# A fifth place for expert weights in a two-layer diffusion MoE kernel, with two buffers of gathered rows in place of four

### Which function is being tuned?

```python
h2 = modulate(rmsnorm(x, g_ffn[l]), sh2, sc2)      # h * (1 + scale) + shift
idx, w = route(h2, w_router, router_bias)          # 8 of 64 experts for each token
# for each expert e, over the rows of the tokens that chose it:
a = h2[rows] @ w_gate[e]                           # 1024 -> 256
b = h2[rows] @ w_up[e]                             # 1024 -> 256
y = (silu(a) * b) @ w_down[e]                      # 256 -> 1024
x = x + gt2 * (segment_sum(y * w) + shared(h2))    # back to the tokens
...
return rmsnorm(x, g_final)
```

### What was edited?

A fifth slot for an expert is made of two places: gate and up lie in the columns of `mods` that hold the shift and scale of the second norm, and down lies where the third and fourth buffer of gathered rows were. `x_g` has two buffers, so the gather of unit i+2 waits until unit i is flipped (before: the gather of unit i+4). The units of both layers are the same as before; only their notation changes (the branch for four experts in three units is not used). A table of slots replaces `(n + 3) % 4`: an expert takes the slot whose last unit comes first, and the fifth expert, n = 4, waits for no other expert. Loads by the routed order wait for `h2_ready` as well, since the norm reads the columns. The gain of the final norm goes to other columns, and its load is issued later.

```diff
+SLOTS = 5
+FIRST_SLOTS = (3, 0, 1, 2, 4)
+EXTRA_SLOT = 3
+GATHERED = 2
...
-        x_g = view(A, 4096, 4, D)
+        x_g = view(A, 2048, 2, D)
...
         def slot_gu(s):
+            if s == 4:
+                return mods[:, :, 0:2, :].rearrange("p g a (b f) -> p g (a b) f", f=FE)
             return ring[:, s * SLOT:s * SLOT + GU_W].rearrange("p (g k f) -> p g k f", g=2, k=DK)
         def slot_dn(s):
+            if s == 4:
+                return view(A + 2048, 2048, 2, D)
             return ring[:, s * SLOT + GU_W:(s + 1) * SLOT].rearrange("p (j n) -> p j n", j=2)
...
                     for n in fresh(l, i):
                         if n >= FIXED:
-                            sp.wait_ge(S["d_filled"], unit[n - 4] + 1)
+                            if earlier[n] is not None:
+                                sp.wait_ge(S["d_filled"], last[earlier[n]] + 1)
                             load_down(n, experts[n])
                 sp.wait_ge(S["order_ready"], 1)
+                sp.wait_ge(S["h2_ready"], nt)
                 for i in range(n_units):
                     for n in fresh(l, i):
                         if n >= FIXED:
                             experts[n] = expert_at(n)
-                            sp.wait_ge(S["gu_filled"], unit[n - 4] + 1)
+                            if earlier[n] is not None:
+                                sp.wait_ge(S["gu_filled"], last[earlier[n]] + 1)
                             load_gate_up(n, experts[n])
...
-                sp.wait_ge(S["d_filled"], unit[EXPERTS - 3] + 1)
+                sp.wait_ge(S["d_filled"], last[holder[0]] + 1)
                 load_w_in(sp, l + 1, 0, 5)
-                sp.wait_ge(S["gu_filled"], unit[EXPERTS - 2] + 1)
+                sp.wait_ge(S["gu_filled"], last[holder[1]] + 1)
                 load_w_in(sp, l + 1, 5, DK)
...
-                    pool.dma_start(mods[:, 1, 0, :], a["g_final"].partition_broadcast(P)).then_inc(S["last_gain_in"], 16)
...
+                if l == DEPTH - 1:
+                    pool.dma_start(mods[:, 1, 2, :], a["g_final"].partition_broadcast(P)).then_inc(S["last_gain_in"], 16)
-                for i in range(AHEAD):
+                for i in range(GATHERED):
                     pool.wait_ge(S["idx_ready"], i + 1)
-                    gather(i % 4, i).then_inc(S["gathered"][i % 4], 16)
+                    gather(i, i).then_inc(S["gathered"][i], 16)
                 for i in range(n_units):
-                    if i + AHEAD < n_units:
-                        pool.wait_ge(S["idx_ready"], i + AHEAD + 1)
+                    if i + GATHERED < n_units:
+                        pool.wait_ge(S["idx_ready"], i + GATHERED + 1)
                         pool.wait_ge(S["xt_filled"], i + 1)
-                        gather(i % 4, (i + AHEAD) % LISTS).then_inc(S["gathered"][i % 4], 16)
+                        gather(i % GATHERED, (i + GATHERED) % LISTS).then_inc(S["gathered"][i % GATHERED], 16)
                     if i and not summed(l):
                         pool.wait_ge(S["y_ready"], 2 * i)
                         scatter((i - 1) % 2, (i - 1) % LISTS).then_inc(S["scattered"][(i - 1) % 2], 16)
```

More of the change, by code:

```diff
@@ L112, in expert_units @@
 def expert_units(layer):
-    sizes = [1] * 4 + [1, 1, 2] * 14 + [2, 1, 1] if active_tiles(layer) == TILES else [2, 2] + ([1] + [2] * 7) * 4
+    kinds = "ssssdspsspsspsspsspsspsspsspsspsspsspsspsspssppss" if active_tiles(layer) == TILES else "pp" + "sppppppp" * 4
     todo, n = [], 0
[L117 to L121, removed]
+    for kind in kinds:
+        if kind == "s":
+            todo.append(((n, 0, P),))
+            n += 1
+        elif kind == "d":
+            todo += [((n, 0, P),), ((n, P, P),)]
+            n += 1
+        elif kind == "p":
+            todo.append(((n, 0, P // 2), (n + 1, 0, P // 2)))
+            n += 2
+        else:
+            todo += [((main, 0, 96), (n + 1, 32 * j, 32)) for j, main in enumerate((n, n + 2, n + 3))]
+            n += 4
     return todo
@@ L128, in summed, with last_unit, fresh, slot_plan @@
     return active_tiles(layer) == LATENT_TILES
-def unit_of(layer):
-    return {n: i for i, ns in enumerate(expert_units(layer)) for n in ns}
-def first_row(layer, i):
+def last_unit(layer):
+    return {n: i for i, parts in enumerate(expert_units(layer)) for n, _, _ in parts}
+def fresh(layer, i):
     todo = expert_units(layer)
-    return P if i and todo[i] == todo[i - 1] else 0
-def fresh(layer, i):
-    return () if first_row(layer, i) else expert_units(layer)[i]
+    seen = {n for parts in todo[:i] for n, _, _ in parts}
+    return [n for n, _, _ in todo[i] if n not in seen]
+def slot_plan(layer):
+    last = last_unit(layer)
+    slot, turn, earlier, holder = {}, {}, {}, {}
+    for n in range(EXPERTS):
+        if n < SLOTS:
+            s, turn[n], earlier[n] = FIRST_SLOTS[n], 0, None
+        else:
+            s = min(holder, key=lambda s: (last[holder[s]], s))
+            turn[n], earlier[n] = turn[holder[s]] + 1, holder[s]
+        slot[n], holder[s] = s, n
+    return slot, turn, earlier, holder
 def capacities(layer):
     rows = [0] * EXPERTS
-    for ns in expert_units(layer):
-        for n in ns:
-            rows[n] += P // len(ns)
+    for parts in expert_units(layer):
+        for n, _, r in parts:
+            rows[n] += r
     return rows
@@ L497, in slot_gu @@
         def slot_gu(s):
+            if s == 4:
+                return mods[:, :, 0:2, :].rearrange("p g a (b f) -> p g (a b) f", f=FE)
             return ring[:, s * SLOT:s * SLOT + GU_W].rearrange("p (g k f) -> p g k f", g=2, k=DK)
         def slot_dn(s):
+            if s == 4:
+                return view(A + 2048, 2048, 2, D)
             return ring[:, s * SLOT + GU_W:(s + 1) * SLOT].rearrange("p (j n) -> p j n", j=2)
-        def expert_slot(i):
-            return (i + 3) % 4
         SHARED_SLOT = 2
-        EXTRA_PLACE = EXPERTS - 4
-        EXTRA_SLOT = expert_slot(EXTRA_PLACE)
         psum_filled = sem("psum_filled")
@@ L546, in layer_sems @@
             many = {name: [sem(f"{name}{s}_{l}") for s in range(n)]
-                    for name, n in (("w_in_in", 1 if l else 3), ("gu_in", 4), ("dn_in", 4), ("gathered", 4), *(() if summed(l) else (("scattered", 2), ("y_in", 4))))}
+                    for name, n in (("w_in_in", 1 if l else 3), ("gu_in", SLOTS), ("dn_in", SLOTS), ("gathered", GATHERED), *(() if summed(l) else (("scattered", 2), ("y_in", 4))))}
             return {**named, **many}
@@ L639, in _ @@
                 sp.dma_start(slot_dn(SHARED_SLOT), a["w_sh_down"][l].rearrange("(p j) n -> p j n", j=2)).then_inc(S["shared_in"], 16)
-                todo, unit = expert_units(l), unit_of(l)
-                n_units = len(todo)
+                last = last_unit(l)
+                slot, turn, earlier, holder = slot_plan(l)
+                n_units = len(expert_units(l))
                 gates, ups = (a[name][l].rearrange("e (p k) f -> e p k f", k=DK) for name in ("w_gate", "w_up"))
@@ L646, in load_gate_up @@
                 def load_gate_up(n, e):
-                    s = expert_slot(n)
+                    s = slot[n]
                     for g, w in enumerate((gates, ups)):
@@ L712, in _ @@
                 n_extra = sp.value_load(extra_row[0:1, 0:1], min_val=0, max_val=MAX_EXTRA)
-                sp.wait_ge(S["d_filled"], unit[EXTRA_PLACE] + 1)
+                sp.wait_ge(S["d_filled"], last[holder[EXTRA_SLOT]] + 1)
                 with sp.If(n_extra > 0):
@@ L798, in _ @@
                 load_mods(l, 3, 2, 0, streams, S["mods_in"])
-                if l == DEPTH - 1:
-                    pool.dma_start(mods[:, 1, 0, :], a["g_final"].partition_broadcast(P)).then_inc(S["last_gain_in"], 16)
                 for t in range(nt):
@@ L1201, in norm_tile @@
                     dve.wait_ge(S["last_gain_in"], 16)
-                    dve.scalar_tensor_tensor(out=h_rows[:, t, :], in0=x_rows[:, t, :], scalar=stats[:, 3, t:t + 1], in1=mods[:, 1, 0, :],
+                    dve.scalar_tensor_tensor(out=h_rows[:, t, :], in0=x_rows[:, t, :], scalar=stats[:, 3, t:t + 1], in1=mods[:, 1, 2, :],
                                              op0=ALU.mult, op1=ALU.mult).then_inc(S["out_ready"], 1)
@@ L1408, in make_g @@
                 def make_g(i):
[L1410 to L1415, removed]
+                    e, lo, n = todo[i][0]
+                    if len(todo[i]) == 1 or n == P // 2:
+                        shape = [P, N, len(todo[i]), n]
+                        return dve.tensor_tensor(one_hot[:, i % 2, 0:N, :].rearrange("p t (h n) -> p t h n", n=n),
+                                                 slots_iota[:, lo:lo + n].unsqueeze(1).unsqueeze(1).broadcast_to(shape),
+                                                 posm[:, 0:N, e:e + len(todo[i])].unsqueeze(3).broadcast_to(shape), ALU.is_equal)
+                    at = 0
+                    for e, lo, n in todo[i]:
```

(50 more changed lines are left out.)

### Where does the old version spend its time?

The page is one execution under the profiler, slowest core; times in us unless marked ns, Lnnn a source line. Parts: engine busy times, 40 slices in busy tenths (PEclk is TensorE's granted clock), DMA queues, the critical chain, the costliest instruction groups (busy, mean ns, idle before and its releaser), DMA issues.

```text
span 1819.1 us, 19983 instructions
## 1 busy us (share of the span) xinstructions
PE 1642.1 (90%) x6998; PEld 780.0 (43%) x6999; DVE 683.3 (38%) x1664; ACT 340.1 (19%) x745; POOL 232.5 (13%) x264
## 2 busy tenths in 40 slices
PE   3999888998999999999999747989799999999996
PEld 1445334554444444444444324555344444444442
DVE  1124445464222222222222156554444444444444
ACT  0222333101111111111111112241111111111111
POOL 1011120001112112111121032001100000000000
PEclk9999999999999999999999967998899999999998
DMA  9655675224799999999999795324499999999993
GB/s 373 226 195 197 218 270 209 102 107 178 262 394 415 415 411 407 402 394 396 379 381 378 278 333 171 141 89 175 161 397 417 420 418 419 415 419 415 407 420 130
DMA packets 116901, 560.80 MB, mean 308 GB/s; under 512 B 21536, under 2 KB 40288, under 8 KB 60096
## 3 DMA queue, kind: packets, MB, share of 16 engines
q1 hardware_dynamic: 87760, 464.35, 63.6%
q0 software_dynamic: 29040, 95.14, 14.0%
HBM read 557.25 MB, written 30.47 MB: 323 GB/s over the span
## 4 chain that ended last, share of the span: by engine, by line
PE 82%; DVE 8%; issue 5%; DMA 3%; ACT 1%; SPq 1%; POOL 0%; DVEq 0%; ACTq 0%
PE bank L1968 32%; PE bank L1976 17%; PE bank L1713 16%; PE bank L1956 5%; PE bank L1882 2%; PE bank L1728 2%; PE bank L1679 2%; DMA mods<-in_w_mod 2%; PE bank L1981 2%; DMA ring<-in_w_mod 1%; PE bank L2001 1%; PE bank L2002 1%; DVE ring L1236 1%; DVE arena L1561 1%; PE bank L1837 1%
## 5 line engine op out<-in xcount | busy, mean ns | idle before, releaser
L1968 PE MATMUL bank<-ring,arena 128*64 128x512 f32 (+1 forms) x2064 | 598.3, 599 | 15.6 <-issue 15.6
L1968 PEld LDWEIGHTS bank<-ring,arena 128*64 128x64 f32 (+1 forms) x2064 | 221.0, 154 | 332.4 <-issue 328.4
L1976 PE MATMUL bank<-ring,arena 128*64 128x512 f32 (+1 forms) x1032 | 307.8, 599 | 1.4 <-ACT arena L1072 1.4
L1713 PE MATMUL bank<-ring,arena 128*128 128x512 f32 (+3 forms) x720 | 286.4, 555 | 9.8 <-ACT arena L944 3.4
L1561 DVE TENSOR_TENSOR arena<-arena,bank 128x256 f32<-128x256 f32 x84 | 35.4, 422 | 505.5 <-PE bank L1968 458.1
L815 POOL DMA_INDIRECT arena<-h_d,row_idx x84 | 97.2, 1157 | 942.1 <-DVE row_idx L1423 499.4
L1713 PEld LDWEIGHTS bank<-ring,arena 128*128 128x128 f32 x720 | 135.3, 199 | 148.6 <-issue 131.8
L1976 PEld LDWEIGHTS bank<-ring,arena 128*64 128x64 f32 (+1 forms) x1032 | 104.6, 152 | 148.6 <-issue 147.6
L1067 ACT ACTIVATE arena<-bank 128x256 f32<-128x256 f32 x84 | 32.2, 383 | 551.6 <-PE bank L1968 551.6
L1728 PE MATMUL bank<-ident,arena 128*128 128x128 f32 (+1 forms) x382 | 60.7, 295 | 73.4 <-issue 33.9
L1956 PE MATMUL bank<-ident,arena 128*128 128x128 f32 x672 | 95.4, 287 | 1.8 <-DVE arena L1512 1.8
(11 more groups left out here) (205 smaller groups left out, 1291.5 us busy)
## 6 DMA issues: line engine op xcount, KB each, us to landing
ring<-in_w_gate SPq DMA_DIRECT2D x128, 1024.0 KB, 10.2
ring<-in_w_up SPq DMA_DIRECT2D x128, 1024.0 KB, 17.1
ring<-in_w_down SPq DMA_DIRECT2D x128, 1024.0 KB, 17.9
mods<-in_w_mod POOLq DMA_DIRECT2D x41, 1024.0 KB, 4.9
ring<-expert_rows SPq DMA_DIRECT2D x12, 1024.0 KB, 10.1
ring<-in_w_out SPq DMA_DIRECT2D x2, 4096.0 KB, 14.7
ring<-in_w_mod SPq DMA_DIRECT2D x1, 4096.0 KB, 14.1
ring<-in_w_in SPq DMA_DIRECT2D x2, 2048.0 KB, 28.7
```

The source lines that it names most:

```text
L1713: mm = pe.matmul(b[:, 0:cols], lhs(k), rhs(k), start=(k == 0), stop=(k == n - 1))
L1968: mm = pe.matmul(split(bank[part, :], (2, FE)), x_gT[:, x, k, part], slot_gu(w)[:, :, k, :], start=(k == 0), stop=(k == DK - 1))
L1976: mm = pe.matmul(banks[6 + c][part, :], hid_T[:, x, k, part], slot_dn(w)[:, k, 512 * c:512 * c + 512], start=(k == 0), stop=(k == 1))
```

### How fast was the old version?

| what | value |
|---|---|
| median of three runs | 1821.64 us (1820.27 to 1826.82) |
| profiled execution, its own time | 1821.21 us |
| its span | 1819.1 us |
| PE (matmul) busy | 1642.1 us, 90% |
| DVE, ACT, POOL busy | 683.3, 340.1, 232.5 us |
| HBM over the span | 323 GB/s |
| gate and up products, L1968, and down products, L1976 | 598.3 and 307.8 us busy |
| flips of the gathered rows, L1956 | 95.4 us busy |
| gathers, L815, and scatters, L822 | 84 and 50 issues |

### Did it help?

New time over old: 1.0224, so slower.

The changed kernel takes 1860.39 us (median of 4 runs, 1857.99 to 1873.17) against 1820.98 us for the kernel before beside it: a ratio of 1.0224 with a 95% interval of 1.0172 to 1.0275. It is slower by about 39 us. The profiled execution has a span of 1860.2 us, 41.1 us more than the span of before.

A forecast was written before the change was run, and what follows sets the result against it. TensorE and the weight stream were both taken to be near their limits in the expert stages. From 1822 us, 22 us lost in layer 0 and 6 us gained in layer 1 gave 1838 us, between 1804 and 1872.

The forecast's parts named there:

- 22 in layer 0's experts: Layer 0's experts: 27 us of later gather landings, less about 5 us of vanished DMA waits, added to the time.
- 6 gained in layer 1's: Layer 1's experts: an earlier start of the weight stream gains 6 us; no scatter holds GpSimd, gathers keep two units.
- The relief that was argued for: Layer 0's DMA queues: longer units relieve them, so a gather behind its scatter lands after 9.5 us, not 10.9.
- the full 10.9 us: Layer 0, bad case: gathers land as late as second-issued scatters; costs 90 us less what the slackened stream returns, near 1880.
- About 5 us were to come back: Layer 0's experts: DMA waits that vanish return about 5 of the 27 us lost to late gathers.
- The way to the other side: Both layers: gathers land within 8.8 us, nothing waits, ending at 1808 us; faster by over 0.5% had 0.30.
- their 7 us: Each layer's experts: one expert's 3.1 MB moves into half-idle DMA time, 7.5 us a layer at 418 GB/s.

### Why was the prediction right, and where its sum was off?

The forecast was 1838 us, between 1804 and 1872, with a chance of 0.54 for slower by over 0.5%; 1860.4 us was measured, a ratio of 1.0224. The direction and the mechanism held, the sizes did not: the rise was 39 us, where the sum had 16, and the measured time lies in a range that is 68 us wide.

The main cause of the outcome is the lead of the gathers in layer 0, the time from a gather's issue to the flips that need its rows. With two buffers of gathered rows GpSimd's program runs scatter of unit i-2, gather of unit i+2, and the gather goes out 2.9 us into the unit before the one that needs it. It takes 10.8 us at the median to land, a unit without waits lasts 11.9, and TensorE waited 15 times for 31.8 us. When only the place of the scatter in GpSimd's program was moved, which gives each gather one more unit, all of these waits went and the ratio to the kernel before fell to 1.0017. With the fifth slot taken out and the two buffers kept it stayed at 1.0183.

The profiled spans differ by 41 us: 28.4 in layer 0's experts, 7.7 in the gap between the layers, 5.1 ahead of layer 0's experts, and nothing in layer 1's. The forecast had 22 in layer 0's experts, 6 gained in layer 1's, and nothing for the two others. Step by step:

- The gather was to go out 2.9 us into the unit, with 8.9 us left: right to a tenth. The scatter went out at 725.0 and the gather at 726.3, in a unit begun at 723.46. One reading behind it was off: the eviction that the scatter waits for was put at 1.6 us into the unit, and it ends 0.7 us into it; the scatter went out at 1.5 us for all that.
- Behind the scatter the gather was to take 9.5 us to land, 0.6 us too long on each of 45 units, 27 us: the term that was mis-sized. The gather took 10.8 us at the median, as long as the scatter had taken when it was the second of the two in the kernel before (10.9 us). The relief that was argued for came as another pattern: not a little on every unit but 0.4 to 3.3 us, mostly above 1.8, on about every third. After a unit that waited, the next gather went out 0.5 us into its unit in place of 2.9 and had time for its 11 us, and the one after that met a lighter queue (6.0 us to land in the one looked at). That the sum of the waits, 31.8 us, came near 27 is luck: it is made up otherwise.
- If the gather took the full 10.9 us, the time was to be near 1880 us. The latency did come out so, and the time did not, as only 15 of 41 gathers kept TensorE waiting. The measured 1860 lies about midway between this case and the forecast.
- The price of the clock was left out. Five units right behind such a wait took 13.65 us in place of 11.87, 9.0 us in all; the one looked at had a granted clock of 0.87.
- About 5 us were to come back as waits for weights that vanish: too little. In layer 0's later part they all went, 11.4 us in one profile of the kernel before and 13.5 in a second. 31.8 + 9.0 - 11.4 = 29.4 us, against 28.4 us measured for the stage.
- The load of the next layer's input projection was missed. The new table of slots gives the last expert of layer 0 slot 0, whose columns that load fills first; before, they came free two units earlier. TensorE's gap between the layers grew from 33.9 to 41.6 us, 7.7 us, and it is back at 34.9 us when that one expert lies in another slot.
- 6 us were to be gained in layer 1: the gain was made and given back. From first to last flip the layer took about 3 to 4 us less and no weight was waited for, but the fifth expert's load, issued 4 us ahead of the first gather, made that gather land after 8.9 us (in the kernel before the first flip began 4.4 us behind the issue), and TensorE waited 4.45 us. The stage was 0.4 us shorter. With the loads from the fifth expert on held until the first gathers had landed that wait was gone.
- Another 5.1 us lay ahead of layer 0's experts, in stretches of lower granted clock. Two profiles of the kernel before started there at 424.2 and 425.4 us, six of kernels with the change or a part of it at 428.4 to 435.9 us. The cause is not settled.
- The way to the other side was that the gather keeps its 8.8 us and both layers gain their 7 us, which ends at 1808 us. With the gathers' waits and the late load of the input projection both repaired, the fifth slot was worth less: a ratio of 0.998, interval 0.9955 to 1.0005.

### What carries over to other kernels?

Count a transfer's lead not from the moment when its buffer comes free, but from when the instruction ahead of it that waits longest, in the program of the engine that issues it, lets it go. Here, with two buffers in place of four, the gather went out only 1.3 us later in a unit but served the very next one, and moving one scatter behind it in the program gave the unit back at no cost that the times show (a ratio of 1.0017, interval 0.9987 to 1.0047). Of two transfers on one queue, give the second the latency that the trace shows for a second one (here 10.8 to 10.9 us, against 8.7 to 8.8 for the first). Where a fixed mapping of slots is replaced by a computed one, look up who holds each slot last when the next stage loads into the same columns.

### What did the hardware show that was not expected?

- The landing time of a gather of up to 128 rows of 4 KB varied with what else was in flight: from 4.3 to 12.4 us in one stage, always behind a scatter. It was 10.8 us at the median, 11.1 us in a unit with a DMA share of 1.01, and 6.0 us in one with a share of 0.74.
- TensorE's granted clock was 0.87 over a unit behind an idle time of only 1.99 us, though it had been busy without a break for 12 us before, and that unit took 1.79 us longer; behind another wait of 2.2 us the unit took 11.95 us, at the usual pace. A wait of 2 us thus sometimes costs nearly twice its length; of the 15 waits, five were followed by a unit so lengthened.
